# Unused tensors that shift the matmul operands to different multiples of 128 bytes

### What is the reference?

```python
for l in range(DEPTH):
    h = rmsnorm(x, ffn1_norm[l])
    x = x + 0.5 * swiglu(h, ffn1_w_gate[l], ffn1_w_up[l], ffn1_w_down[l])   # 1024 -> 2816 -> 1024
    h = rmsnorm(x, mix_norm[l])
    p = h @ w_in[l]
    y_pool = pool_mixer(a, pool_w[l], pool_scale[l])
    y_four = fourier_mixer(f, fourier_w[l])
    y_attn = diff_attention(q, k, v, lam, lam_init, attn_head_norm[l])
    x = x + jnp.concatenate([y_pool, y_four, y_attn], axis=-1) @ w_out[l]
    h = rmsnorm(x, ffn2_norm[l])
    x = x + 0.5 * swiglu(h, ffn2_w_gate[l], ffn2_w_up[l], ffn2_w_down[l])
x = rmsnorm(x, final_norm)
for layer in range(DEPTH):          # the second stack
    h = rms_norm(x, norm_g)
    proj = jnp.einsum('btd,de->bte', h, w_in)
    ...                             # block, dilated and memory attention, gated
    x = x + jnp.einsum('bte,ed->btd', y, w_out)
```

### Which lines change?

Four unused tensors are put between shared buffers (`gap_hid`, 256 bytes in a partition; `gap_hi`, 128; `gap_lo`, 256; `gap_x`, 128), and two placeholders (`first_hid`, `region`) grow by as much as the layout under them. Relative to `w_hi` and `w_lo`, `h_hi` then lies at 128 bytes modulo 512, `h_lo` at 384, and `x_sb` and `raw` at 0 again; `hid_lo` lies at 256 relative to `hid_hi`. No instruction is added or removed.

```diff
         hid_hi = sb("hid_hi", [P, FB, T], F32R, ffn)
+        sb("gap_hid", [P, 64], F32, ffn)
         hid_lo = sb("hid_lo", [P, FB, T], F32R, ffn)
...
-        sb("first_hid", [P, FB * T + 14 * T], F32, first)
+        sb("first_hid", [P, FB * T + 14 * T + 64], F32, first)
...
-        sb("region", [P, 2 * FB * T])
+        sb("region", [P, 2 * FB * T + 128])
         w_hi = sb("w_hi", [P, 2, PANEL], F32R)
         w_lo = sb("w_lo", [P, 2, PANEL], F32R)
+        sb("gap_hi", [P, 32])
         h_hi = sb("h_hi", [P, KB, T], F32R)
+        sb("gap_lo", [P, 64])
         h_lo = sb("h_lo", [P, KB, T], F32R)
+        sb("gap_x", [P, 32])
         x_sb = sb("x_sb", [P, KB, T])
```

### Where does the old version spend its time?

One profiled execution on the slowest core, in us unless ns is written; L12 is line 12 of the kernel. 1 busy time (PEld: TensorE's weight loads), 2 busy tenths in 40 slices (PEclk: granted clock), 3 DMA queues, 4 the chain that ended last, 5 costly groups with the idle time before them and its releaser, 6 DMA issues.

```text
span 2491.6 us, 30091 instructions
## 1 busy us (share of the span) xinstructions
PE 2430.0 (98%) x10934; PEld 1922.1 (77%) x10934; DVE 1176.3 (47%) x1805; ACT 1008.0 (40%) x1545; POOL 1121.9 (45%) x828
## 2 busy tenths in 40 slices
PE   9999999999999999999999999999999998999988
PEld 7888888668888888888888668888887676776756
DVE  6444115574555105555025665555036655466552
ACT  5333223453222124222133544222235877357772
POOL 5455445325554544555445425555444233343333
PEclk9999999999999999999999999999999999999999
DMA  4222223203222222222223212222232222132212
GB/s 174 101 87 98 102 102 117 85 34 112 90 101 101 93 93 102 94 91 101 102 85 134 72 55 94 101 101 87 99 135 96 78 85 64 68 109 66 85 64 85
DMA packets 37529, 233.18 MB, mean 94 GB/s; under 512 B 5184, under 2 KB 5312, under 8 KB 10816
## 3 DMA queue, kind: packets, MB, share of 16 engines
q1 hardware_dynamic: 36000, 226.51, 26.3%
q10 hardware_dynamic: 1440, 5.45, 0.6%
HBM read 223.55 MB, written 2.10 MB: 91 GB/s over the span
## 4 chain that ended last, share of the span: by engine, by line
issue 58%; POOL 42%; POOLq 1%
POOL w_lo L450 42%; POOLq L444 0%; POOLq L448 0%; POOLq L215 0%; POOLq L450 0%; POOLq L1922 0%
## 5 line engine op out<-in xcount | busy, mean ns | idle before, releaser
L450 POOL TENSOR_TENSOR w_lo<-raw,w_hi 128x512 fp32r<-128x512 f32 x824 | 1121.7, 1393 | 1369.1 <-ACT w_hi L945 1369.0
L458 PE MATMUL ps<-h_hi,w_hi 128*128 128x512 f32 x2304 | 916.4, 398 | 17.1 <-DVE h_lo L1368 10.8
L945 ACT ACTIVATE w_hi<-raw 128x1024 fp32r<-128x1024 f32 x412 | 413.7, 1053 | 1206.6 <-PE ps L460 1199.8
L460 PE MATMUL ps<-h_hi,w_lo 128*128 128x512 f32 x2304 | 900.2, 391 | 0.0
L459 PE MATMUL ps<-h_lo,w_hi 128*128 128x512 f32 x2304 | 899.6, 390 | 0.0
L458 PEld LDWEIGHTS ps<-h_hi,w_hi 128*128 128x128 f32 x2304 | 433.7, 188 | 118.1 <-POOL w_lo L450 11.8
L460 PEld LDWEIGHTS ps<-h_hi,w_lo 128*128 128x128 f32 x2304 | 433.6, 188 | 92.2
L459 PEld LDWEIGHTS ps<-h_lo,w_hi 128*128 128x128 f32 x2304 | 433.9, 188 | 89.9 <-issue 3.4
L460 PE MATMUL ps<-hid_hi,w_lo 128*128 128x512 f32 x704 | 274.1, 389 | 0.0
L459 PE MATMUL ps<-hid_lo,w_hi 128*128 128x512 f32 x704 | 274.1, 389 | 0.0
L458 PE MATMUL ps<-hid_hi,w_hi 128*128 128x512 f32 x704 | 274.1, 389 | 0.0
(11 more groups left out here) (242 smaller groups left out, 2034.4 us busy)
## 6 DMA issues: line engine op xcount, KB each, us to landing
raw<-in_stream SPq DMA_DIRECT2D x206, 1024.0 KB, 4.8
hraw<-xs SPq DMA_DIRECT2D x96, 64.0 KB, 2.0
x_sb<-in_x SPq DMA_DIRECT2D x4, 512.0 KB, 8.1
out_x<-x_sb SPq DMA_DIRECT2D x8, 256.0 KB, 2.7
mem_sb<-in_mem ACTq DMA_DIRECT2D x1, 1024.0 KB, 4.7
rec_sb<-in_recip ACTq DMA_DIRECT2D x2, 512.0 KB, 5.0
memn<-in_mem ACTq DMA_DIRECT2D x1, 1024.0 KB, 5.1
dist_sb<-in_dist ACTq DMA_DIRECT2D x2, 448.0 KB, 3.0
```

The source lines that it names most:

```text
L450: gp.tensor_tensor(w_lo[:, s, c], raw[:, s, c], w_hi[:, s, c].bitcast(F32), ALU.subtract).then_inc(lo_split, 1)
L458: pe.matmul(dst, l_hi, r_hi, start=first, stop=False)
L460: return pe.matmul(dst, l_lo, r_hi, start=False, stop=last)
L945: act.activation(w_hi[:, s, c], raw[:, s, c], ACT.Copy).then_inc(hi_split, 1)
```

### How fast was the old version?

| | |
|---|---|
| time, median of 3 runs | 2494.14 us (2491.28 to 2494.87) |
| profiled execution, span | 2491.6 us |
| TensorE matmul busy (PE) | 2430.0 us, 98%, 10934 matmuls |
| TensorE weight loads busy (PEld, overlaps PE) | 1922.1 us, 77% |
| VectorE busy (DVE) | 1176.3 us, 47% |
| ScalarE busy (ACT) | 1008.0 us, 40% |
| GpSimd busy (POOL) | 1121.9 us, 45% |
| HBM traffic | 223.55 MB read, 91 GB/s over the span |

### What was expected?

The prediction took TensorE, busy without a gap in the feed-forwards at 2.4 GHz, to bound the kernel; its terms summed to about 0 us, leaving the time at 2494 us (predicted 2493.5 us, range 2486 to 2500).

### Faster or slower?

New time over old: 1.0141, so slower.

The kernel with the shifted buffers took 2527.57 us (median of 4 runs, 2524.76 to 2528.74) where the kernel before took 2493.09 us beside it. The ratio is 1.0141, with a 95% interval of 1.0128 to 1.0154, so the change costs about 34.5 us. The profiled execution has a span of 2526.3 us against 2491.6 us.

The account below looks back on a forecast made before the run.

Parts of the forecast that it names:

- The change can act only through how fast an engine reads or writes the shifted buffers: Whole kernel: the diff adds or removes no instruction or wait, so only buffer access speed could change; sum about 0 us.
- Equal steps look like a fixed cost of changing weights, which no address changes: TensorE's matmul stream: 226.7 ns steps, the same for all three operand pairs, were taken as independent of buffer addresses.
- Something that depended on traffic in the memory would vary with it: Feed-forwards: 443 matmuls fit in 100 us whether VectorE worked 54 us or 23, which was taken to speak against collisions.
- The moving read is not held up either: TensorE's matmuls: 256 columns cost a marginal 106 ns, already one column a cycle at 2.4 GHz.
- About 14 ns a step: Some 9,000 matmuls on h and hid: non-column time, about 130 us or 5%, partly winnable if weight load and operand collided.
- The strongest slower case: The 9,000 matmuls: a shifted row makes each 1 ns longer, adding 9 us and giving 2503 us.
- The chance of 0.11 that I gave to slower: Whole kernel: chance 0.11 for slower by over 0.2%, beside 0.75 for within 0.2% and 0.14 for faster.

### Why was the prediction wrong?

The time was expected to stay at 2493.5 us, within 2486 to 2500 us; it rose by 34.5 us, to 2527.57 us. The time was lost in TensorE's own stream of matmuls. A step is the distance between the starts of two matmuls that follow each other; h are the normed activations, and hid those between the two halves of a feed-forward. A stream of matmuls in which the weights and the moving operand stand at addresses that differ by 128 bytes modulo 256 runs at 232.8 to 233.3 ns a step, and at 226.7 to 227.3 ns where the difference is 0 or 256 modulo 512. The change took about 7,100 matmuls, those with h, from the one to the other. With the weights moved by the same 128 bytes as h, those matmuls went back to 227.2 ns and the matmuls on hid, whose own buffers hadn't moved, went up to 233.3 ns (2504.85 us in all). That run excludes the absolute address as the cause.

- **"The change can act only through how fast an engine reads or writes the shifted buffers": right.** No instruction and no wait was added; TensorE's busy time rose by 37.8 us, and VectorE, ScalarE and GpSimd stayed within about 1 us.
- **"Equal steps look like a fixed cost of changing weights, which no address changes": this is the step that failed.** The steps of the kernel before were equal over all operand pairs because all those buffers stood at the same address modulo 512. The trace of the kernel before held no case of another difference, so it couldn't say what one would do. I took the lack of variation in the trace for a lack of dependence.
- **"Something that depended on traffic in the memory would vary with it": sound for the other engines' traffic, and no argument about TensorE's own.** The weights of the next matmul are loaded while the present one runs, in every step alike. With weights and h moved together, the extra cost on hid stood in full in a stretch where VectorE worked 0.09 us of 100, and in the 746 steps in which VectorE, ScalarE and GpSimd were all idle (233.3 ns).
- **"The moving read is not held up either", since 256 more columns lengthen a matmul by 106 ns, one column a cycle: at most true of the layout before.** The 106 ns came from matmuls whose operands were aligned too, so they say nothing of another layout.
- **About 14 ns a step (226.7 ns less 212 ns for 512 columns) could be won if they were collisions: none was.** In no layout tried was the mean step of a stream under 226.67 ns, that of hid before the change. Whatever these 14 ns are, the layouts tried didn't touch them. The old layout, with all differences 0, was already as fast as any layout tried; the idea behind the shift, that equal addresses collide, has the sign wrong for differences of 32, 64 and 128 bytes, and 256 bytes made no difference.
- **The strongest slower case, 1 ns a matmul on all 9,000, gave 2503 us.** It had the right form, a small cost in each matmul, but no reason for it, and was wrong in size and in reach: 5.5 ns, on the 7,100 with h only, for 39 us of TensorE time, of which about 3 us were made up in idle time. The chance of 0.11 that I gave to slower was too low for a term that one extra nanosecond moves by 9 us.

The Trainium skill, in "TensorE: Matmul & The Clock Gate" (Step-by-step: what each phase is for), says that TensorE has two independent read ports in SBUF, so that loading the next weights doesn't take bandwidth from the running matmul; "SBUF — State Buffer" (SBUF: two separate sides) says that TensorE never waits on anyone there. The traces agree for the aligned layout as far as they go, with 443 matmuls in 100 us whatever VectorE did. They disagree on the first for the others: with only `w_lo` moved by 128 bytes, matmuls whose moving operands stood where they had stood took 5 to 7 ns more in the steps where `w_lo` is loaded or used. The measurement decides: the pace of the stream depends on where the weights and the moving operand stand relative to each other.

What stays open is the mechanism below that: why 256 bytes is the period, why 32 bytes cost as much as 128, why 64 bytes cost 2.2 ns in some stages and 6.6 ns in others, and whether what must match is the moving operand and the weights it is multiplied with, or the weights being loaded beside it. The three matmuls of a product are hi by hi, then the one with `h_lo` moving, then the one with `w_lo` held. With only `h_lo` moved by 128 bytes their steps were 234.8, 233.7 and 230.0 ns, with only `w_lo` moved 227.3, 232.4 and 233.9 ns. If only the load beside the moving operand counted, both runs would have their one mismatch in the same place, the second step, where `w_lo` is loaded while `h_lo` moves, and one would expect the same steps to be slow. If the weights multiplied with the operand count, the mismatch is in the second step of the one run and in the third of the other, and in both that step and the one before it are slow. That favours the second reading, but it doesn't explain why the step before is slow, nor the 230.0 ns. In the 192 matmuls with the roles swapped, with `w_lo` moved and now the moving one, its own step alone was slow (234.2 ns against 226.7 and 225.8 ns). So neither reading is shown.

### What carries over to other kernels?

In a kernel bound by a stream of fp32r matmuls, keep the weights and the moving operand at the same address modulo 256 bytes; a difference of 32 or 128 bytes cost 2.4 to 2.9% of every matmul in the stream, and one misplaced buffer of the four (`h_lo` alone, 2529.31 us) cost as much as two (2527.57 us). Only 0, 32, 64, 128, 256 and 384 bytes were tried, all with 512 columns and 128 x 128 weights. When a trace shows a cost as constant, ask first whether the thing that the change varies varied at all in that trace. Where one term has thousands of repeats, a nanosecond each is the size of the whole range, and the range should say so.

### What did the runs show of the hardware that was not expected?

- The step of a 512-column fp32r matmul depends on the difference of the two operands' addresses: 0 or 256 bytes 226.7 to 227.3 ns, 128 bytes 232.8 to 233.3 ns, 64 bytes 228.9 or 233.3 ns, 32 bytes 233.3 ns.
- Three steps in a row, one product, mostly add up to one of a few values about 7 ns apart: 680 ns where all addresses agree, 687 ns with 64 bytes in its cheaper stretches, 693 ns with `w_lo` alone moved, and 700 ns with `h_lo` alone moved, with 32 bytes, and with 64 bytes in its dearer stretches. At 128 bytes the sums of the alternating stream go between 696 and 704 ns.
- The slow stream isn't evenly slow: at 128 bytes it alternates in some stages between 229 and 238 ns, and the same addresses can settle in different patterns (233.3 ns in one stage, 232.4 ns in another).
- The duration of a single weight load hardly shows it (188 to 189 ns in all groups on h); only the distance between the matmuls' starts does.
- VectorE's most frequent operation that writes `h_lo` (56 times) took 991 ns before and 994 ns after in the mean.
